# The prompt's output projection inside the last two cache steps, and the sample queries ahead of the sample keys

## The chip, the cores and the metric

One core of one Trainium2 chip. The metric is the device time of one execution in microseconds; the time before is the median of three runs. Everything is computed in float32.

## What is computed

One inference step of a small decoder for two groups of tokens that share all weights: a prompt of 256 tokens and 8 sample tokens (264 columns in all), width 1024, two layers. Layer 1 is a gated MLP mixer, layer 2 is attention; each is followed by a mixture of 16 experts of which every token uses two. The change touches only the attention layer and what leads over into the second mixture of experts:

```
q = rope(rms(rms_norm(x) @ w_q));  k, v = shared projection of x       # 8 heads of 128
prompt:  o = softmax(causal q k^T) v                                   # 256 tokens, per head
samples: per sample 8 cached pages of 128 rows in k and v,
         blocks of 2 pages; the block with the least mean score is dropped, own row added
x = x + o @ w_o
h = rms_norm(x); router logits = h @ [w_rg, w_re]; then the experts
```

## The kernel before

The residual stream lies transposed in SBUF as xT, 8 column blocks of 128 features by 264 tokens (256 of the prompt, then 8 of the samples). Weights and cache pages pass through a ring of 8 slots of 2 MB. Every engine has its own program, in order, and all waiting is by semaphores written out by hand; the order of the calls in each program is the schedule. SP issues all weight and page loads in one list, each behind a wait for the slot's last reader. The lists K_SLOT, V_SLOT, W_O and the expert slots (line 317 on) say which slot holds what; a stage that shares a slot waits for its last reader.

**Attention's head** (before the steps). TensorE multiplies the samples' 8 rows with w_q and w_k (sample_part, L1323: 4 strips of 32 columns of the array, added up by sample_sum, L1331), then projects the prompt in units of 128 tokens by 512 features (project, L1347). ScalarE copies and squares the samples, VectorE normalizes and rotates them (norm_samples, L1828), makes the own scores q.k of each sample (L1856 to L1858), and begins with the keys of sample 0. The queries of a sample are spread over 128 partitions by a product (queries, L1364), and keys(s, n), L1808, multiplies half a cached page (4 heads) by them, 16 page halves to a sample. Units of the prompt are normalized between page halves (norm_unit, L1840 on).

**Cache steps** s = 1 to 8. In step s VectorE does the keys of sample s (none in step 8) and, at fixed page halves n, the parts of the softmax of sample s - 1: block choice (`blocks`, from L1887 on), maxima, shift, row_sums, denominators, and at n = 0 the result of the step before. TensorE does, in this order: the turn of the maxima, the spread of the maxima (L1441), the row sums (L1453), the product of the page values (L1462, 16 products of 512 columns on 32 columns of the array), the result products (L1471), the next step's query spread (L1364), and open_step (L1417, plus the other query spread). ScalarE makes the exponentials and copies the value product.

Prompt heads are fitted into steps 5 to 8, two a step. A head is: prompt_logits on TensorE (L1394, L1395), prompt_max on VectorE (L1877 to L1882, on one score buffer s3), exp_prompt on ScalarE (L849), prompt_norm on VectorE, scale_prompt on ScalarE (L866), prompt_turn on TensorE (three transposes, L1403), keep_pT on ScalarE (L856), prompt_values on TensorE (L1410, L1411), keep_po on ScalarE (L860). In a step of before TensorE has the first head's values between the value product and the result products, and the second head's turn and values after the next query spread.

**Output projection and router** (after step 8). For each of 8 column blocks j, TensorE does 8 products of 264 columns (L1498), VectorE adds (L1962), ScalarE squares and scales by the gain (L682, L684), TensorE sums the squares and multiplies with the router weights (L944, L947) and turns the scaled block into rows (L957). Then follow the turn of the logits (L1116), the root (L692, L694), and the choice of experts. SP loads the first down weights after the value product of step 8 and the second gate weights after the whole projection:

```
load(0, GATE0[layer], gate, KT)          # after the value product of step 7
sp.wait_ge(s_made, 4 * NS)
load(0, UP0[layer], up, KT)
sp.wait_ge(pv_out, NS)
load(0, DOWN0[layer], down, FT)
sp.wait_ge(wo_out, KT)
load(1, GATE_ODD[layer], gate, KT)
sp.wait_ge(half_read, HALVES_FROM + 2 * layer + 1)
```

The last wait is for the first half of the first pair's gate products; all further expert weights come behind it.

## Time and profile before

| | |
|---|---|
| median of 3 runs | 1012.71 us (1012.09 to 1016.75) |
| the profiled execution, its own time | 1010.94 us |
| its span, first to last instruction | 1009.2 us |
| TensorE busy | 925.3 us, 92% |
| VectorE busy | 372.9 us, 37% |
| ScalarE busy | 159.9 us, 16% |
| mean granted TensorE clock | 0.955 of full speed |
| mean transfer rate | 324 GB/s |

PE is TensorE, DVE is VectorE, ACT is ScalarE, SP the engine whose queue issues the loads. L12 is line 12 of the kernel before. Matmuls are pipelined, so a busy TensorE is not one at its peak. A float32 product shows as two instructions, so a count of x16 of L1347 is eight products. A bracket behind a row names the idle time before it and what ended it.

### The profile page before, as it was taken

What the parts mean: (1) busy time and instruction counts of PE and PEld (TensorE: products, weight loads), DVE (VectorE), ACT (ScalarE), POOL (GpSimd) and SP (SyncE); (2) the same over time, 40 slices, a digit from 0 to 9 for tenths busy, and PEclk for the clock granted to TensorE, in tenths of its full rate; (3) what the DMA queues carried; (4) which work ended last, traced back from release to release, by engine and by line L of the source; (5) the groups of instructions that cost most, each with busy time, mean ns of one, the idle gap of its engine ahead of it and who ended that gap; (6) DMA issues with size and microseconds to landing.
All of it is one profiled execution on the core that took longest, in us unless ns stands there. A gap on an engine that the chain in (4) does not pass through costs nothing.

```text
span 1009.2 us, 12482 instructions
## 1 busy us (share of the span) xinstructions
PE 925.3 (92%) x4255; PEld 505.0 (50%) x4255; DVE 372.9 (37%) x1799; ACT 159.9 (16%) x402; POOL 40.8 (4%) x61
## 2 busy tenths in 40 slices
PE   6999999999999989987999989775999999989997
PEld 5888888763444433433344333333674444444333
DVE  2143541022222222214597756788112221222113
ACT  2102001022000000002323220223313000000001
POOL 3000110000000000000000000000000000000000
PEclk9999999999999999999999998766899999999999
DMA  9912648029999999999679999998817989999992
GB/s 360 383 57 93 209 146 332 1 112 412 391 393 419 423 423 421 419 412 392 242 255 342 403 335 400 411 410 350 347 41 277 418 319 422 425 421 418 421 417 77
DMA packets 62783, 326.75 MB, mean 324 GB/s; under 512 B 6188, under 2 KB 6412, under 8 KB 51832
## 3 DMA queue, kind: packets, MB, share of 16 engines
q1 hardware_dynamic: 57392, 312.56, 77.3%
q0 software_dynamic: 4432, 11.10, 3.5%
q10 hardware_dynamic: 896, 2.30, 0.6%
q8 instruction: 34, 0.56, 0.2%
q14 instruction: 29, 0.24, 0.1%
HBM read 323.10 MB, written 6.52 MB: 327 GB/s over the span
## 4 chain that ended last, share of the span: by engine, by line
PE 72%; DMA 13%; DVE 9%; SPq 3%; issue 2%; ACT 2%; ACTq 0%; DVEq 0%; POOLq 0%
PE bank L1202 16%; PE bank L1027 12%; DMA ring<-in_moe_w_gate 10%; PE bank L1234 8%; PE bank L1347 7%; PE bank L1081 6%; PE bank L1178 4%; DVE ring L1808 4%; PE bank L1498 3%; SPq L465 3%; PE bank L1462 2%; DMA h_rows<-arena 2%; PE bank L1364 2%; PE bank L1022 1%; PE bank L1323 1%
## 5 line engine op out<-in xcount | busy, mean ns | idle before, releaser
L1202 PE MATMUL bank<-ring,arena 128*64 128x512 f32 x1024 | 230.8, 604 | 17.0 <-DMA ring<-in_moe_w_gate 14.0
L1202 PEld LDWEIGHTS bank<-ring,arena 128*64 128x64 f32 x1024 | 76.7, 139 | 161.0 <-issue 159.6
L1027 PE MATMUL bank<-arena,ring 128*128 128x264 f32 x512 | 120.4, 393 | 0.1
L1234 PE MATMUL bank<-ring,arena 128*64 128x512 f32 x512 | 113.4, 595 | 2.0 <-ACT arena L761 2.0
L1808 DVE CUSTOM_DVE_ANT_0 ring<-ring,bank 128x128 f32<-128x128 f32 x512 | 110.8, 280 | 8.4 <-PE bank L1364 7.0
L1027 PEld LDWEIGHTS bank<-arena,ring 128*128 128x128 f32 x512 | 96.8, 192 | 16.4
L1712 DVE TENSOR_TENSOR xT<-xT,bank 128x264 f32<-128x264 f32 x128 | 54.2, 428 | 123.2 <-PE bank L1178 122.1
L1347 PE MATMUL bank<-ring,arena 128*128 128x512 f32 x192 | 93.1, 635 | 1.2 <-ACT arena L880 1.2
L1234 PEld LDWEIGHTS bank<-ring,arena 128*64 128x64 f32 x512 | 36.2, 137 | 67.6 <-issue 65.2
L1178 PE MATMUL bank<-arena 128*128 128x264 f32 x256 | 67.1, 399 | 1.8 <-ACT arena L766 1.7
L1347 PEld LDWEIGHTS bank<-ring,arena 128*128 128x128 f32 x192 | 37.2, 202 | 52.5 <-issue 49.5
L1178 PEld LDWEIGHTS bank<-arena 128*128 128x128 f32 x256 | 45.6, 189 | 33.1 <-issue 22.7
L1081 PE MATMUL bank<-arena,ring 128*128 128x264 f32 x256 | 58.1, 386 | 0.0
L1721 DVE TENSOR_TENSOR arena<-arena,bank 128x512 f32<-128x512 f32 x16 | 11.0, 688 | 124.6 <-PE bank L1202 124.6
L1081 PEld LDWEIGHTS bank<-arena,ring 128*128 128x128 f32 x256 | 48.2, 190 | 8.0
L1745 DVE COPY arena<-bank 128x512 f32<-128x512 f32 x16 | 11.1, 692 | 97.8 <-PE bank L1234 97.8
L1808 DVE DVE_READ_ACCUMULATOR2_ANT arena<- 128x1 f32 x512 | 41.4, 81 | 0.0
L761 ACT ACTIVATE arena<-bank 128x512 f32<-128x512 f32 x16 | 9.6, 597 | 170.2 <-PE bank L1215 170.2
L1462 PE MATMUL bank<-ring,arena 128*32 128x512 f32 x256 | 32.9, 658 | 0.0
L1498 PE MATMUL bank<-arena,ring 128*128 128x264 f32 x128 | 31.0, 400 | 0.5 <-issue 0.5
L759 ACT ACTIVATE arena<-bank 128x512 f32<-128x512 f32 x16 | 9.6, 597 | 123.7 <-PE bank L1202 123.7
L766 ACT ACTIVATE arena<-bank 128x512 f32<-128x512 f32 x16 | 9.6, 597 | 112.7 <-PE bank L1234 112.7
(255 smaller groups left out, 787.8 us busy)
## 6 DMA issues: line engine op xcount, KB each, us to landing
ring<-in_moe_w_gate SPq DMA_DIRECT2D x32, 2048.0 KB, 21.2
ring<-in_moe_w_up SPq DMA_DIRECT2D x28, 2048.0 KB, 18.1
ring<-in_moe_w_down SPq DMA_DIRECT2D x28, 2048.0 KB, 16.4
ring<-in_cache_k SPq DMA_DIRECT2D x64, 512.0 KB, 9.1
ring<-in_cache_v SPq DMA_DIRECT2D x64, 512.0 KB, 7.6
ring<-in_a_w_in SPq DMA_DIRECT2D x7, 2048.0 KB, 34.4
ring<-in_a_w_out SPq DMA_DIRECT2D x4, 2048.0 KB, 7.9
ring<-in_moe_w_up SPq DMA_DIRECT2D x8, 1024.0 KB, 9.6
```

Of the source, the lines that this page charges most:

```text
L465: sp.dma_start(slot(first + e, k), weights[bass.ds(2 * i + e, 1)].rearrange("e p k n -> (e p) k n"))\
L1027: return mm(bank[:, 0:T], slot(base + k // 2, 2)[:, k % 2, j * P:(j + 1) * P], hT[:, k, :], start=(k == 0), stop=(k == KT - 1))
L1081: last = mm(PB[j % 2][:, 0:T], slot(c // 4, 4)[:, c % 4, j * P:(j + 1) * P], vT[:, c, :], start=(c == 0), stop=(c == CT - 1))
L1178: last = mm(y_bank(i, j)[:, 0:T], dr[:, j, :], sT, start=True, stop=True)
L1202: last = mm(bank[64 * e:64 * e + 64, :], hg[:, int(odd), k, CAP * e:CAP * (e + 1)], slot(base + e, KT)[:, k, :], start=(k == 0), stop=(k = ...
L1234: last = mm(PB[4 + half][64 * e:64 * e + 64, :], heT[:, f, CAP * e:CAP * (e + 1)], slot(down[0] + e, FT)[:, f, 512 * half:512 * (half + 1) ...
L1347: last = mm(PB[u % 2][:, :], h[:, k, t * P:(t + 1) * P], slot(W_QKV[m][half], KT)[:, k, :], start=(k == 0), stop=(k == KT - 1))
L1364: mm(PB[6 + half][:, :], bc(ident[0:NS, s:s + 1], [NS, P]), q_s[0:NS, 512 * half:512 * (half + 1)], start=True, stop=True).then_inc(qb_out, 1)
L1462: last = mm(PB[4][32 * q:32 * q + 32, :], pe4[:, c, g, :], W[:, v_slot, (g % 4) * D + 512 * half:(g % 4) * D + 512 * (half + 1)], start=(g ...
L1498: last = mm(PB[j % 2][:, 0:T], slot(W_O[h // 4], 4)[:, h % 4, j * P:(j + 1) * P], aT[:, h, :], start=(h == 0), stop=(h == H - 1))
L1712: v.tensor_tensor(xT[:, j, :], xT[:, j, :], y_bank(i, j)[:, 0:T], ALU.add).then_inc(moe_done if isinstance(i, int) and i == NPAIR - 1 else ...
L1808: last = v.tensor_tensor_reduce(kb, kb, PB[6 + half][:, i * P:(i + 1) * P], 1.0, 0.0, ALU.mult, ALU.add, sc[:, c, g, h:h + 1])
```

## The change

It has two parts. The first puts four prompt heads into each of steps 5 and 6, with two score buffers (s3, p3 and their small tiles) that alternate, and moves the prompt's 256 columns of the output projection, with their sums and squares, into steps 7 and 8 as `attention_out(j)`, four column blocks a step. The samples' 8 columns are projected on their own after step 8, in strips as in the head, and have their own router products. The output weights and the value pages of sample 7 exchange their slots and their places in the load list, and the second gate's weights load ahead of the first down weights. The second part reorders the head: the samples' query sums go ahead of the second half of the key products, and the keys of sample 0 begin before the sample keys are normalized. row_bank, turn_h and the shape of the router's tail follow.

```
-PROMPT_HEADS = [(), (), (), (), (), (0, 1), (2, 3), (4, 5), (6, 7)]
+PROMPT_HEADS = [(), (), (), (), (), (0, 1, 2, 3), (4, 5, 6, 7), (), ()]
+WO_STEPS = (7, 8)
...
-        W_O = (1, 0)
+        W_O = (4, 5)
...
-        V_SLOT = [(0, 4), (6, 0), (6, 0), (4, 0), (7, 3), (1, 5), (3, 2), (4, 5)]
+        V_SLOT = [(0, 4), (6, 0), (6, 0), (4, 0), (7, 3), (1, 5), (3, 2), (1, 0)]
...
                 else:
                     sp.wait_ge(pv_out, NS)
-                load(0, DOWN0[layer], down, FT)
-                if layer == 1:
-                    sp.wait_ge(wo_out, KT)
-                load(1, GATE_ODD[layer], gate, KT)
+                    load(1, GATE_ODD[layer], gate, KT)
+                    sp.wait_ge(part_out, 4)
+                    load(0, DOWN0[layer], down, FT)
...
-                    (s_made, 26, load_v, 7, 0), (pv_out, 6, load_v, 7, 1),
-                    (pv_out, 6, load_w_o, 0, 0), (s_made, 28, load_w_o, 0, 1)):
+                    (s_made, 26, load_w_o, 0, 0), (pv_out, 6, load_w_o, 0, 1),
+                    (pv_out, 6, load_v, 7, 0), (s_made, 28, load_v, 7, 1)):
```

ScalarE:

```
             keep_parts(0, (PB[4], PB[5]))
+            square_samples(0, (PB[4], PB[5]))
             keep_parts(1, (PB[2], PB[3]))
-            square_samples(0, (PB[4], PB[5]))
             square_samples(1, (PB[2], PB[3]))
...
+                b = h % 2
                 act.wait_ge(ps_max, h + 1)
+                if h >= 2:
+                    act.wait_ge(pT_out, h - 1)
...
+            def square_prompt(j):
+
+                act.wait_ge(wo_added, j + 1)
+                nc.scalar.activation(sqM[:, j, 0:NP_TOK], xT[:, j, 0:NP_TOK], ACT.Square).then_inc(sq_made, 1)
+                nc.scalar.activation(hT[:, j, 0:NP_TOK], xT[:, j, 0:NP_TOK], ACT.Copy, scale=gains[:, G_M + 1, j:j + 1])\
+                    .then_inc(hx_made, 1)
...
                 if prompt:
                     exp_prompt(prompt[0])
+                    exp_prompt(prompt[1])
+                if s == 7:
+                    act.wait_ge(k_stored, 80)
+                    act.wait_ge(stored, 64)
+                    square_prompt(0)
+                    square_prompt(1)
+                elif s == 8:
+                    square_prompt(3)
+                    square_prompt(4)
+                    square_prompt(5)
...
                     scale_prompt(prompt[0])
                     keep_pT(prompt[0])
-                for h in prompt[1:]:
-                    exp_prompt(h)
+                    exp_prompt(prompt[2])
+                    keep_po(prompt[0])
+                    scale_prompt(prompt[1])
+                    exp_prompt(prompt[3])
...
                 if prompt:
-                    keep_po(prompt[0])
-                for h in prompt[1:]:
+                    keep_pT(prompt[1])
+                    keep_po(prompt[1])
+                for h in prompt[2:]:
                     scale_prompt(h)
                     keep_pT(h)
                     keep_po(h)
```

TensorE:

```
             sample_part(0, hq, 0, (PB[4], PB[5]))
-            sample_part(1, hk, KT, (PB[2], PB[3]))
+            sample_part(1, hk, KT, (PB[2], PB[3]), (0,))
             sample_sum(0, (PB[4], PB[5]))
+            sample_part(1, hk, KT, (PB[2], PB[3]), (1,))
+            project(0, first_half)
             sample_sum(1, (PB[2], PB[3]))
-            project(0, range(KT))
             pe.wait_ge(samp_made, 1)
             queries(0, 0)
             queries(0, 1)
+            project(0, second_half)
             project(1, range(KT))
             turn(0)
+            project(2, range(KT))
             pe.wait_ge(own_in, 1)
             mm(PB[5][:, 0:H * NS], ones[0:NS, :], ownx[0:NS, :, :].rearrange("p h s -> p (h s)"), start=True, stop=True)\
                 .then_inc(own_out, 1)
-            project(2, range(KT))
...
+            def attention_out(j):
+
+                if j == 0:
+                    pe.wait_ge(po_kept, H)
+                if j >= 2:
+                    pe.wait_ge(wo_added, j - 1)
+                for h in range(H):
+                    if j == 0 and h % 4 == 0:
+                        arrived(pe, "w_o", W_O[h // 4])
+                    last = mm(PB[j % 2][:, 0:NP_TOK], slot(W_O[h // 4], 4)[:, h % 4, j * P:(j + 1) * P], aT[:, h, 0:NP_TOK],
+                              start=(h == 0), stop=(h == H - 1))
+                last.then_inc(wo_out, 1)
+                if j:
+                    sum_and_route(1, sqM, j - 1)
...
                 if prompt:
                     prompt_logits(prompt[0])
+                if s in WO_STEPS:
+                    attention_out(4 * (s - WO_STEPS[0]))
                 pe.wait_ge(pm_made, s)
                 wait_for(pe, att_made, s - 1)
                 tr(PB[5][0:H, 128:256], pmx, ident).then_inc(pm_turned, 1)
+                if prompt:
+                    prompt_logits(prompt[1])
+                if s in WO_STEPS:
+                    attention_out(4 * (s - WO_STEPS[0]) + 1)
...
                 if prompt:
+                    prompt_logits(prompt[2])
                     prompt_turn(prompt[0])
-                for h in prompt[1:]:
-                    prompt_logits(h)
+                    prompt_values(prompt[0])
+                    prompt_logits(prompt[3])
+                if s in WO_STEPS:
+                    attention_out(4 * (s - WO_STEPS[0]) + 2)
                 pe.wait_ge(rs_made, s)
                 mm(PB[5][:, 264:272], ones, rsum, start=True, stop=True).then_inc(den_out, 1)
+                if s == NS:
+                    attention_out(KT - 1)
...
                 last.then_inc(pv_out, 1)
                 if prompt:
-                    prompt_values(prompt[0])
+                    prompt_turn(prompt[1])
+                    prompt_values(prompt[1])
+                    prompt_turn(prompt[2])
+                    prompt_values(prompt[2])
+                if s == WO_STEPS[0]:
+                    attention_out(3)
+                if s == NS:
+                    sum_and_route(1, sqM, KT - 1)
+                    pe.wait_ge(hx_made, HX + 2 * KT)
+                    turn_tile(0)
                 pe.wait_ge(ov_made, s)
                 pe.wait_ge(vec_own, s)
...
-                for h in prompt[1:]:
-                    prompt_turn(h)
-                    prompt_values(h)
                 if s < NS:
                     open_step(s + 1)
+                if prompt:
+                    prompt_turn(prompt[3])
+                    prompt_values(prompt[3])
+            pe.wait_ge(wo_added, KT)
+            turn_tile(1)
+            pe.wait_ge(lgT_made, 2)
+            turn_logits(0)
+            turn_logits(1)
             pe.wait_ge(att_made, NS + 1)
...
+                    last = mm(PB[4 + half][32 * c:32 * c + 32, :], aT[:, h, T - 32:T],
+                              slot(W_O[h // 4], 4)[:, c, 512 * half:512 * (half + 1)],
+                              start=(h < 4), stop=(h >= 4), tile_position=(0, 32 * c))
+            last.then_inc(part_out, 1)
+            pe.wait_ge(part_kept, 8)
             for j in range(KT):
...
+                last = mm(PB[1][:, 256 + NS * j:256 + NS * (j + 1)], parts[2][:, j // 4, (j % 4) * P:(j % 4 + 1) * P],
+                          const("sum4"), start=True, stop=True)
```

VectorE:

```
             norm_samples(0, (PB[4], PB[5]), q_s)
-            norm_samples(1, (PB[2], PB[3]), k_s)
...
             for n in range(2 * NPAGE):
                 keys(0, n)
+                if n == 0:
+                    norm_samples(1, (PB[2], PB[3]), k_s)
+                elif n == 10:
+                    own_scores()
...
-                after = {0: blocks, 3: maxima, 6: shift, 9: row_sums, 14: denominators} if s in UNIT_STEPS else \
-                    {0: blocks, 2: maxima, 4: shift, 6: row_sums, 12: denominators}
-
-                prompt_after = {1: (prompt_max, 0), 5: (prompt_norm, 0), 10: (prompt_max, 1), 13: (prompt_norm, 1)}
+                after = {0: blocks, 3: maxima, 6: shift, 9: row_sums, 14: denominators} if s in UNIT_STEPS + WO_STEPS else \
+                    {0: blocks, 2: maxima, 4: shift, 7: row_sums, 12: denominators}
+
+                prompt_after = {1: (prompt_max, 0), 3: (prompt_max, 1), 5: (prompt_norm, 0), 6: (prompt_max, 2),
+                                8: (prompt_norm, 1), 9: (prompt_max, 3), 11: (prompt_norm, 2), 14: (prompt_norm, 3)}
+                out_after = {7: {2: 0, 5: 1, 10: 2}, 8: {2: 4, 5: 5, 12: 6, 15: 7}}.get(s, {})
```

out_after holds the adds of the column blocks (add_out), at page half n of step 7 or 8; block 3 is added at the start of step 8.

## Rows read from the trace of the kernel before

**Rows 1.** Windows of 20 us: length, busy time of PE, PEld, DVE, ACT, POOL, clock, DMA.

```profile
660.00:680.00 20.00, 13.81 (x68) 7.90 (x68) 17.52 (x147) 6.18 (x18) 0.00 (x0) 0.67 1.03 409
...
740.00:760.00 20.00, 18.89 (x111) 13.82 (x110) 4.89 (x20) 6.50 (x16) 0.57 (x1) 1.00 0.32 119
```

**Rows 2.** A window of 30 us in the second mixture of experts.

```profile
940.00:970.00 30.00, 28.46 (x130) 11.58 (x128) 6.13 (x13) 2.39 (x4) 0.00 (x0) 0.96 1.02 423
```

**Rows 3.** Timeline of VectorE: the first instruction of the block choice, steps 5, 7, 8.

```profile
633.61 0.23 DVE L1887 TENSOR_REDUCE arena<-bank 128x32 f32<-128x64 f32 x1 [6.36 <-PE bank L1417]
...
678.43 0.23 DVE L1887 TENSOR_REDUCE arena<-bank 128x32 f32<-128x64 f32 x1 [1.83 <-PE bank L1417]
...
700.05 0.23 DVE L1887 TENSOR_REDUCE arena<-bank 128x32 f32<-128x64 f32 x1 [1.66 <-PE bank L1417]
```

**Rows 4.** Chain that ended last, in order of time: start, length, work; projection and router.

```profile
717.59 12.36 PE bank L1498 x48
729.94 0.34 PE bank L944
730.28 0.22 PE bank L947
...
730.98 3.56 PE bank L1498 x16
...
756.31 0.24 ACT rms_tok L694
```

**Rows 5.** The same chain in step 3: sample projection and result products.

```profile
582.13 3.64 PE bank L1323 x32
...
600.79 1.05 PE bank L1471 x8
```

**Rows 6.** The same chain in steps 5 to 7, TensorE.

```profile
643.19 0.90 PE bank L1403 x3
...
644.52 0.85 PE bank L1395 x2
...
645.60 5.18 PE bank L1462 x32
...
655.76 2.00 PE bank L1364 x2
...
676.42 1.22 PE bank L1410 x2
677.64 0.43 PE bank L1411 x2
```

**Rows 7.** ScalarE: two rows of the chain, then the timeline of one exponential.

```profile
642.34 0.81 ACT arena L866 x2
...
654.13 0.50 ACT arena L856
...
660.82 0.40 ACT L849 ACTIVATE arena<-arena 128x128 f32<-128x128 f32 x1 [4.80 <-DVE arena L1882]
...
661.62 0.19 ACT L849 ACTIVATION_READ_ACCUMULATOR arena<-arena 128x1 f32 x1
```

**Rows 8.** Timeline of VectorE: first and last instruction of step 5's first prompt maximum.

```profile
636.37 0.55 DVE L1877 TENSOR_TENSOR arena<-bank,consts 128x384 f32<-128x384 f32 x1
...
637.60 0.17 DVE L1882 TENSOR_SCALAR arena<-arena 128x2 f32<-128x2 f32 x1
```

**Rows 9.** Attention's head: timelines of VectorE and, in the fourth row, TensorE.

```profile
500.50 0.27 DVE L1808 CUSTOM_DVE_ANT_0 ring<-ring,bank 128x128 f32<-128x128 f32 x1
...
503.00 0.16 DVE L1840 RECIPROCAL arena<-arena 128x4 f32<-128x4 f32 x1
...
505.29 0.28 DVE L1808 CUSTOM_DVE_ANT_0 ring<-ring,bank 128x128 f32<-128x128 f32 x1
...
506.37 7.13 PE L1347 MATMUL bank<-ring,arena 128*128 128x512 f32 x16
...
521.90 0.29 DVE L1808 CUSTOM_DVE_ANT_0 ring<-ring,bank 128x128 f32<-128x128 f32 x1 [1.10 <-PE bank L1364]
```

More of the change, by code:

```diff
@@ L254, in program @@
         aT = region(2112, H, T)
-        s3 = region(0, 3 * P)
-        p3 = region(384, 3 * P)
+        s3, p3 = ([region(off, 3 * P) for off in two] for two in ((0, 1152), (384, 1536)))
         pT3 = region(768, 3 * P)
@@ L1112, in weights_of @@
                     return gate, (UP[l], f"up{l}", i), (DOWN[l], f"down{l}", i)
-                pe.wait_ge(lgT_made, l + 1)
-                for t, (t0, n) in enumerate(TILES):
-                    last = tr(PB[2][0:n, t * by_token:t * by_token + 32 + NGRP + NE], lgT[0:32 + NGRP + NE, t0:t0 + n],
-                              ident[0:32 + NGRP + NE, 0:32 + NGRP + NE])
-                last.then_inc(lg_out, 1)
+                if l == 0:
+                    pe.wait_ge(lgT_made, 1)
+                    for t in range(3):
+                        last = turn_logits(t)
+                    last.then_inc(lg_out, 1)
                 keep_clock(8)
@@ L1312, in _, with sample_part @@
             moe(0)
-            def sample_part(m, h, h_base, banks):
-                for half in range(2):
+            def sample_part(m, h, h_base, banks, halves=(0, 1)):
+                for half in halves:
                     arrived(pe, f"w_{m}", W_QKV[m][half])
@@ L1324, in sample_part @@
                                   start=(k < 4), stop=(k >= 4), tile_position=(0, 32 * c))
-                last.then_inc(part_out, 1)
+                if halves[-1] == 1:
+                    last.then_inc(part_out, 1)
             def sample_sum(m, banks):
@@ L1402, in prompt_turn @@
                 for b in range(3):
[L1403 removed]
+                    last = tr(PB[1][:, b * P:(b + 1) * P], p3[h % 2][:, b * P:(b + 1) * P], ident)
                 last.then_inc(pT_out, 1)
@@ new lines, in _ @@
+            last.then_inc(part_out, 1)
+            pe.wait_ge(part_kept, 8)
+            for j in range(KT):
+                last = mm(PB[1][:, 256 + NS * j:256 + NS * (j + 1)], parts[2][:, j // 4, (j % 4) * P:(j % 4 + 1) * P],
+                          const("sum4"), start=True, stop=True)
+            last.then_inc(wo_out, 1)
+            pe.wait_ge(wo_added, KT + 1)
+            for k in range(KT):
+                mm(PB[2][0:NS, 2 * by_token + 32:2 * by_token + 32 + NGRP + NE], xT[:, k, NP_TOK:T], wr[:, 1, k, :],
+                   start=(k == 0), stop=(k == KT - 1))
@@ L1508, in _ @@
+            pe.wait_ge(sq_made, 3 * KT + 1)
+            for k in range(KT):
+                last = mm(PB[2][0:NS, 2 * by_token:2 * by_token + 2], sqM[:, k, NP_TOK:T], ones[:, 0:2],
+                          start=(k == 0), stop=(k == KT - 1))
+            last.then_inc(lg_out, 1)
+            pe.wait_ge(att_made, NS + 2)
+            turn_tile(2).then_inc(hr_out, 1)
             moe(1)
```

151 lines of the change are left out of this document (88 added, 63 removed).

## The prediction

> **What bounds the kernel now.** The windows of 20 us come first [rows 1]. From 660 to 680 us, inside the cache steps, TensorE is busy for only 13.8 of 20 us at a mean granted clock of 0.67 (a mix of its two levels, 1.2 and 2.4 GHz), while the transfers run at 409 GB/s; from 740 to 760, in the output projection, TensorE is busy for 18.9 us at full clock and the transfers drop to 119 GB/s, since the weights still to come wait for ring slots. That is the idle room and the serial work which the change brings together. In the second mixture of experts the transfers are saturated again, 423 GB/s [rows 2]: from the moment when the first pair of experts frees its first slots, the same weights follow at the same rate in both kernels. Before and after that moment equally much is loaded (first gate, up and down, second gate), so I take the end to move one for one with the router.
>
> The third view is VectorE's order of time. The block choice marks a step's start: steps 5 and 6 together run from 633.61 to 678.43 (44.8 us, 22.4 each), step 7 to 700.05 (21.6) [rows 3]. The marks of 678.43 and 700.05 were released by TensorE (L1417), after VectorE had stood idle for 1.8 and 1.7 us. So a step's end already hangs on TensorE's order of work. From 700.05 to the router's root at 756.55 [rows 4] it is 56.5 us.
>
> **The saving, step 8 and the tail.** A column block of the projection is eight products, 3.56 us at the upper level, so 3.45 for 256 of 264 columns, and two products of L944 and L947, 0.56 [rows 4]: 4.0 a block. In the new step 8 TensorE does four blocks (16.0 us, and 0.6 for the short products between), the value product (16 products of the form of the sample projection, 3.64 [rows 5]), the last sums (0.56), eight transposes of the first tile (three take 0.90 at the lower level [rows 6], so eight 1.2 at the upper) and the four result products (1.05 [rows 5]): 23.1 us after the step's start. The second tile's transposes and the two turns of the logits hide VectorE's last two operations, to 24.7. Then the samples' projection 3.64, its copies (one of 384 columns takes 0.50 [rows 7], so 0.65 for 512), eight sums (four like them 1.05 [rows 5], so 2.1), the add 0.3, sixteen small products (0.13 to 0.26 each; I take 2.6), the roots 0.5: the router's root stands at 34.5 instead of 56.5. **Saving 22.0.** [...]
>
> **The price, steps 5 and 6.** Four heads a step instead of two. One head's maximum takes VectorE 1.4 us, 636.37 to 637.77 [rows 8]; a page half of keys is 0.83, since three lie between 500.50 and 503.00 [rows 9].
> 1. The value product of step 5 starts at 645.60, 12.0 us after the mark, and takes 5.2 [rows 3, 6]. Ahead of it now lie two more maxima and one more page half: 2 x 1.4 + 0.83 = 3.6. It ends at 20.8 instead of 17.2.
> 2. Between it and the result products TensorE now has the second and the third head. They are in order on TensorE, and each hands over to ScalarE twice: transposes 0.5, fourth head's exponential 1.0 (it needs the buffer that those transposes read), copy of the value product 0.6, copy 0.5, values 0.85, copy out 0.5, scaling 0.8, transposes 0.9, copy 0.5, values 1.65: 7.8 us. At the lower level the transposes take L1403's 0.90 and the values 1.22 + 0.43, L1410 and L1411 [rows 6]; on ScalarE a scaling takes 0.81, a copy 0.50, an exponential with its sums 1.0, from 660.82 to 661.81 [rows 7]. The first transposes and values I halve, because the value product has just raised the clock; the later ones stand in pauses: at 655.76, five microseconds after the value product that ended at 650.78, a query product already runs at the lower level.
> 3. Result products 1.05, the next step's query spread (2.0 at the lower level [rows 6]), the page half that needs it 0.83. The new mark stands at 20.8 + 7.8 + 3.9 = 32.5 us. VectorE's own work ends near 23, so it stands idle for some 8.
> 4. In step 6 TensorE still has the second query spread (2.0), the fourth head's transposes, copy and values (0.9 + 0.5 + 1.65) and the first scores (0.85 and half of it [rows 6]), of which 0.5 lies before the mark: the first maximum waits until 6.0 instead of 2.8 [rows 8]. 32.5 + 3.2 = 35.7.
>
> Together 68.2 instead of 44.8: **price 23.4**. With every one of these at the upper level (3.64, 0.45, 0.85 and 1.0 in place of 5.2, 0.9, 1.65 and 2.0, and no stall in step 6) it would be 28.7 a step, a price of 12.6; a VectorE-bound step would pay only 2 x (2 x 1.4 + 0.3) = 6.2.
>
> **Step 7.** The same leftovers of the eighth head end 5.1 us after the mark. The first block waits for them. The first 24 products of the old projection took 12.36 where three times the next eight's 3.56 is 10.7 [rows 4], so 1.7 for the rise of the clock: the first block, 3.45 + 1.7, ends at 10.2. VectorE reaches its add after two more page halves, at 3.7, and stands for 6.5 us; behind it wait its keys, the sample maximum and all that follows. TensorE then goes on with three blocks (12.0), the value product (3.64), the result products (1.05) and 1.4 of short ones: 28.3 instead of 21.6. **Price 6.7**; 2.8 with the clock up throughout (the leftovers by 2.8, the block in 3.45). That ScalarE's squares now stand ahead of the page exponential costs nothing: VectorE's adds come before the shift that the exponential waits for, and if not, at most one square and copy, two of rows 7's copies.
>
> **The moved loads.** On SP the 4.2 MB of the output weights go ahead of step 8's value pages. At 409 GB/s [rows 1] those land 10 us later, covered by steps that are longer; without the cover the step pays up to 10. The second gate's weights no longer wait for the projection, the first down weights wait for the samples' projection instead, hidden by the first pair's gate and up products. POOL issues nothing new, and is idle by 660 [rows 1], so the stores of keys and values that ScalarE now waits for in step 7 have been issued long before.
>
> **The head.** Nothing is removed there, only reordered, and TensorE works there without a gap; at 521.90 VectorE waits 1.10 for it [rows 9]. The own-score product now stands behind the third projection, which ends at 513.5 (506.37 plus 7.13). VectorE makes the own scores after eleven page halves and two unit norms, 500.50 + 9.1 + 2 x 2.3 (503.00 to 505.29) = 514.2 by the old order, and I add 1.0 for its two new waits, for the spread queries and the key norm, less its earlier start. TensorE stands for 0.7 to 1.7, and passes it on at 521.9. Between nothing and 2.3; **I take 2.0**.
>
> **Sum.** 23.4 + 6.7 + 2.0 - 22.0 = +10.1. The profiled execution took 1010.94 us (span 1009.2, 1.7 around it); the median of the runs shown, 1012.71, is 0.2% above. 1010.94 + 10.1 = **1021**.
>
> **A rule against this.** At 655.76 a query product takes 2.00, the lower level, with the engine waiting on others, and the projection from 730.98 on runs at the upper level [rows 4, 6]. The Trainium skill (TensorE: Matmul & The Clock Gate, "HAM oscillation — how this bites in real kernels") says that work strung together keeps the engine warm and waiting throttles it; by it the denser steps would run at the upper level, and the sum would be the first rival's. The trace agrees for dense projection work and not for chains that hand over to ScalarE.
>
> **Rivals.**
> 1. *The clock stays up in steps 5 to 7*, because there are twice as many prompt products a step: 12.6 + 2.8 - 22.0 and nothing at the head = -6.6, **1004**. For: steps with projections work at the upper level. Against: the values at 676.42, which took 1.65 in a chain such as the new one [rows 6]. It decides if the third head's values take under 1 us. 0.18.
> 2. *VectorE alone sets the steps*, the chain hidden behind its keys: 6.2, step 7 some 1 us shorter for lack of maxima, -22: **994**. Against: both marks in rows 3 that TensorE released. 0.12.
> 3. *Price and saving cancel*: step 5 at the lower level, steps 6 and 7 at the upper, 32.5 + 28.7 - 44.8 + 2.8 + 2.0 - 22.0 = -0.8, **1010**. This is also what shows if the weight stream of the experts hid the shift. 0.20.
> 4. *The forecast*, 1016 to 1029: above, the samples' part at the lower level (+3.6), the first block of step 7 wholly so (+1.7), the first transposes and values after the value products too (0.45 + 0.8 a step, +2.5); below, no cost at the head (-2.0) and no stall at step 6's first maximum (-3.2). 0.50.
>
> **Numbers.** Half a per cent, 5.1 us, is about what a measurement of this kernel can tell from no change. Slower 0.49 (the forecast but for 0.01); same 0.24 (rival 3, 0.03 of rival 1 and that 0.01); faster 0.27 (the rest of rival 1, and rival 2). The range, 1000 to 1029, leaves out rival 2 and the outermost of the others, some 0.2 in all; the forecast's own range stands above.
>
> **What would show it.** Right: marks of block choice some 32 and 36 us apart in steps 5 and 6, VectorE idle for 8 us before L1808 of the next step, released by the query product; values of the third head at 1.65; in step 7 an add that waits for six; the router's root 34 to 36 us after step 8's mark; the expert stage as long as before. Wrong: steps under 29 us, or a root that is early by over ten while the end does not move.

## The result, and the profile after

The changed kernel took **1019.0 us** (median of 20 runs, 1015.6 to 1023.3) beside 1011.1 for the kernel before on the same chip: ratio **1.0088**, 95% interval 1.0075 to 1.0101. It is slower by 0.9%: 7.9 us by the two medians, 8.9 by the ratio. The profiled execution took 1021.0 us with a span of 1019.3; that is 10.1 more than the span before, and the account below is of these two executions.

The first view is VectorE's order of time in the changed kernel. L1998 is the first instruction of the block choice, L1914 the keys, L2031 the add of a column block.

```profile
638.80 0.23 DVE L1998 TENSOR_REDUCE arena<-bank 128x32 f32<-128x64 f32 x1 [5.28 <-PE bank L1472]
...
670.44 0.29 DVE L1914 CUSTOM_DVE_ANT_0 ring<-ring,bank 128x128 f32<-128x128 f32 x1 [8.62 <-PE bank L1417]
...
671.35 0.22 DVE L1998 TENSOR_REDUCE arena<-bank 128x32 f32<-128x64 f32 x1
...
705.44 0.29 DVE L1914 CUSTOM_DVE_ANT_0 ring<-ring,bank 128x128 f32<-128x128 f32 x1 [8.43 <-PE bank L1417]
...
706.35 0.22 DVE L1998 TENSOR_REDUCE arena<-bank 128x32 f32<-128x64 f32 x1
...
717.02 0.42 DVE L2031 TENSOR_TENSOR xT<-xT,bank 128x256 f32<-128x256 f32 x1 [7.00 <-PE bank L1486]
...
735.13 0.22 DVE L1998 TENSOR_REDUCE arena<-bank 128x32 f32<-128x64 f32 x1
```

Read the marks by their distances: step 5 takes 32.55, step 6 35.00, step 7 28.78, where before [rows 3] steps 5 and 6 took 44.8 together and step 7 21.6. In brackets stands what the idle time before an instruction was spent on: in both long steps VectorE stands for over eight microseconds, and the query spread of TensorE (L1417) lets it go. The add in step 7 waits 7.00 for the first column block (L1486).

Windows of the changed kernel, columns as in [rows 1]:

```profile
660.00:680.00 20.00, 14.46 (x41) 8.72 (x41) 7.27 (x54) 6.14 (x19) 0.00 (x0) 0.66 0.93 370
...
940.00:970.00 30.00, 27.86 (x134) 12.41 (x134) 6.71 (x14) 2.98 (x5) 0.99 (x1) 1.00 1.01 421
```

Against [rows 1, 2]: TensorE is hardly busier in this window (14.5 of 20 us where it was 13.8), at the same mean clock, while VectorE falls from 17.5 to 7.3. The window holds the end of step 5 and the start of step 6; over the whole of step 5 TensorE is busy for 23.0 of 32.6 us and VectorE for 22.0, where before it was 14.8 and 19.4 of 22.2. Four heads were put in, and the engine that feeds the rest of the step stands still for a long stretch. The second expert stage streams as before, 421 GB/s.

The chain of waits, steps 5 and 6 (L1543 value product, L1458 transposes, L858 exponential, L933 copy of the value product, L865 copy, L1465 and L1466 values, L876 scaling, L1561 result products, L1417 query spread, L1990 the first maximum of step 6):

```profile
654.33 4.91 PE bank L1543 x32
659.24 0.49 PE bank L1458 x3
...
660.13 0.68 ACT arena L858 x3
660.80 0.48 ACT arena L933
...
661.71 0.70 PE bank L1465 x2
...
662.95 0.80 ACT arena L876 x2
...
663.79 0.90 PE bank L1458 x3
664.72 0.50 ACT arena L865
665.26 1.22 PE bank L1465 x2
666.48 0.43 PE bank L1466 x2
666.91 1.50 PE bank L1561 x8
668.40 2.00 PE bank L1417 x2
...
677.40 0.57 DVE arena L1990
```

Six times the chain changes between TensorE and ScalarE from the end of the value product (659.24) to the result products (666.91). From 663.79 on, three transposes take 0.90, the values of a head 1.22 + 0.43, a query spread 2.00: the lower clock level, in the middle of the step.

The end of the attention in the same view (L1589 samples' projection, L1600 and L1604 small products, L1187 gathers):

```profile
759.02 3.61 PE bank L1589 x32
...
765.67 0.56 PE bank L1600 x16
766.24 0.39 PE bank L1604 x16
...
772.50 5.99 PE bank L1187 x12
```

The router's root (L700 on ScalarE, 766.82 plus 0.24) stands 31.9 us behind the mark of step 8, where it was 56.5. The first expert products start at 780.41 and before at 771.18, 45.3 and 71.1 behind that mark.

At the attention's head, TensorE's order of time in the changed kernel (L1434 own-score product, L1400 units of the projection), a window of it behind the wait, and the unit at the same place in the order of time of the kernel before:

```profile
516.42 0.43 PE L1434 MATMUL bank<-arena,consts 8*128 8x64 f32 x2 [2.17 <-DVE arena L1965]
...
517.46 8.54 PE L1400 MATMUL bank<-ring,arena 128*128 128x512 f32 x16
```

```profile
517.00:520.00 3.00, 3.00 (x7) 1.47 (x6) 2.96 (x28) 0.60 (x1) 0.00 (x0) 0.51 1.03 418
```

```profile
513.78 7.03 PE L1347 MATMUL bank<-ring,arena 128*128 128x512 f32 x16
```

TensorE waits 2.17 for VectorE, and the unit behind the wait takes 8.54 instead of 7.03: the clock is at 0.51 for three microseconds of it.

**Where the 10.1 us lie**, from the marks of the two traces. The attention's first product starts 1.1 later, before anything that the change touches; in the twelve traces of this case it starts anywhere from 474.20 to 479.59. From there to the mark of step 1 it is 50.37 instead of 46.32: **+4.05**. From the mark of step 1 to that of step 5, 110.62 in both. Steps 5 and 6: +10.36 and +12.37, together **+22.7**; step 7 **+7.2**. From step 8's mark to the first expert products **-25.9**. From there to the end 238.9 instead of 238.0: **+0.9**.

### The profile page after: what moved, and what is told of

Its sections match the earlier page's. It is cut to its first block, busy times and chain, and to the rows that moved or that the text cites. A ratio compares the mean times of both kernels' runs of the same rounds, so it can differ in the third digit from the quotient of the medians.

```text
span 1019.3 us, 12642 instructions
## 1 busy us (share of the span) xinstructions
PE 938.5 (92%) x4334; PEld 514.1 (50%) x4334; DVE 374.3 (37%) x1802; ACT 159.4 (16%) x404; POOL 40.8 (4%) x61
## 4 chain that ended last, share of the span: by engine, by line
PE 71%; DMA 12%; DVE 10%; SPq 3%; ACT 2%; issue 2%; ACTq 0%; POOLq 0%; DVEq 0%
PE bank L1254 16%; PE bank L1079 12%; DMA ring<-in_moe_w_gate 9%; PE bank L1286 8%; PE bank L1133 6%; PE bank L1400 5%; DVE ring L1914 4%; PE bank L1230 4%; PE bank L1486 3%; SPq L465 3%; PE bank L1543 2%; DMA h_rows<-arena 2%; PE bank L1417 2%; PE bank L1074 1%; PE bank L1375 1%
## 5 line engine op out<-in xcount | busy, mean ns | idle before, releaser
L1254 PE MATMUL bank<-ring,arena 128*64 128x512 f32 x1024 | 231.1, 605 | 17.9 <-DMA ring<-in_moe_w_gate 14.8
L1914 DVE CUSTOM_DVE_ANT_0 ring<-ring,bank 128x128 f32<-128x128 f32 x512 | 111.5, 280 | 29.0 <-PE bank L1417 27.6
L1079 PE MATMUL bank<-arena,ring 128*128 128x264 f32 x512 | 121.1, 395 | 0.1
L1079 PEld LDWEIGHTS bank<-arena,ring 128*128 128x128 f32 x512 | 97.2, 193 | 16.6
L1400 PE MATMUL bank<-ring,arena 128*128 128x512 f32 x192 | 94.8, 645 | 1.2 <-ACT arena L907 1.2
L1400 PEld LDWEIGHTS bank<-ring,arena 128*128 128x128 f32 x192 | 37.8, 206 | 52.9 <-issue 50.1
L1230 PEld LDWEIGHTS bank<-arena 128*128 128x128 f32 x256 | 45.6, 189 | 33.1 <-issue 22.7
L1133 PE MATMUL bank<-arena,ring 128*128 128x264 f32 x256 | 58.1, 386 | 0.0
L1133 PEld LDWEIGHTS bank<-arena,ring 128*128 128x128 f32 x256 | 48.2, 190 | 8.0
L1851 DVE COPY arena<-bank 128x512 f32<-128x512 f32 x16 | 11.1, 692 | 97.8 <-PE bank L1286 97.8
L1914 DVE DVE_READ_ACCUMULATOR2_ANT arena<- 128x1 f32 x512 | 41.3, 81 | 0.0
L767 ACT ACTIVATE arena<-bank 128x512 f32<-128x512 f32 x16 | 9.6, 597 | 170.3 <-PE bank L1267 170.3
L1486 PE MATMUL bank<-arena,ring 128*128 128x256 f32 x128 | 31.1, 399 | 0.5 <-ACT arena L869 0.5
L1543 PE MATMUL bank<-ring,arena 128*32 128x512 f32 x256 | 31.3, 627 | 0.0
L765 ACT ACTIVATE arena<-bank 128x512 f32<-128x512 f32 x16 | 9.6, 597 | 124.8 <-PE bank L1254 124.8
L1486 PEld LDWEIGHTS bank<-arena,ring 128*128 128x128 f32 x128 | 24.9, 200 | 5.1 <-issue 0.8
```

The costliest lines, as they stand in the source:

```text
L1079: return mm(bank[:, 0:T], slot(base + k // 2, 2)[:, k % 2, j * P:(j + 1) * P], hT[:, k, :], start=(k == 0), stop=(k == KT - 1))
L1133: last = mm(PB[j % 2][:, 0:T], slot(c // 4, 4)[:, c % 4, j * P:(j + 1) * P], vT[:, c, :], start=(c == 0), stop=(c == CT - 1))
L1230: last = mm(y_bank(i, j)[:, 0:T], dr[:, j, :], sT, start=True, stop=True)
L1254: last = mm(bank[64 * e:64 * e + 64, :], hg[:, int(odd), k, CAP * e:CAP * (e + 1)], slot(base + e, KT)[:, k, :], start=(k == 0), stop=(k = ...
L1400: last = mm(PB[u % 2][:, :], h[:, k, t * P:(t + 1) * P], slot(W_QKV[m][half], KT)[:, k, :], start=(k == 0), stop=(k == KT - 1))
L1486: last = mm(PB[j % 2][:, 0:NP_TOK], slot(W_O[h // 4], 4)[:, h % 4, j * P:(j + 1) * P], aT[:, h, 0:NP_TOK], start=(h == 0), stop=(h == H - 1))
```

## The experiments

My theory: the price of four heads is the serial chain behind the value product, made longer by the clock that falls in its pauses; the saving at the tail is real and smaller than that price; the head loses by a wait. Rivals: the two parts of the change disturb each other; the hand-overs alone or the clock alone is the price; the column blocks save nothing where they are.

**The two parts, each alone.** In e1_prompt_part the head is put back, here TensorE's part of it (ScalarE's square and VectorE's norm and own scores go back as well):

```
-            sample_part(1, hk, KT, (PB[2], PB[3]), (0,))
+            sample_part(1, hk, KT, (PB[2], PB[3]))
             sample_sum(0, (PB[4], PB[5]))
-            sample_part(1, hk, KT, (PB[2], PB[3]), (1,))
-            project(0, first_half)
             sample_sum(1, (PB[2], PB[3]))
+            project(0, range(KT))
...
-            project(0, second_half)
...
-            project(2, range(KT))
             pe.wait_ge(own_in, 1)
...
+            project(2, range(KT))
```

> The prompt's part alone, the head as before. My theory: the reordered head costs 4.0 us in the trace of the changed kernel (49.3 us from the first sample product to step 1's first keys, 45.2 before), so this is 4 us faster than the changed kernel, 0.4 to 0.5% slower than before; the head takes 45.2 us again, steps 5 and 6 stay near 32.5 and 35, step 7 near 28.8. Rival (the head is neutral, the prompt part makes all of it): as slow as the changed kernel, 0.9%.

In e2_head_part the same lines are changed the other way in the kernel before, and nothing else.

> The head's part alone, on the kernel before. My theory: 4 us slower than before (0.4%), the own-score product waiting some 2 us and the third unit's successor at the lower clock level behind it. Rival (the earlier keys pay later in steps 1 to 4, and the head's 4 us are made up): no change. Rival that the reorder does what its description suggests: faster than before.

Measured: 1015.3, ratio 1.0047 (1.0030 to 1.0065), and 1014.5, ratio 1.0031 (1.0008 to 1.0055). The sum, 0.78%, agrees with the 0.88% of both. With the old head, steps 5 to 7 take 31.3, 35.9 and 29.3, 30.0 more than before, as in the changed kernel (29.9). The new head alone has the same wait (2.18) and a unit of 8.66 behind it; steps 5 to 7 stay at 22.2, 23.3 and 21.5. The parts add up.

**The head without its wait.** e3_own_late moves the own-score product behind the fourth unit and the second query spread:

```
             project(2, range(KT))
-            pe.wait_ge(own_in, 1)
-            mm(PB[5][:, 0:H * NS], ones[0:NS, :], ...).then_inc(own_out, 1)
             turn(1)
...
             queries(1, 1)
+            pe.wait_ge(own_in, 1)
+            mm(PB[5][:, 0:H * NS], ones[0:NS, :], ...).then_inc(own_out, 1)
             turn(2)
```

> The changed kernel with the own-score product behind the fourth unit and the query spread, so that TensorE waits for nothing there. My theory: the wait of 2.2 us and the slow unit (8.5 instead of 7.1) both go, the head takes 45.5 to 46, some 3.5 us faster than the changed kernel, 0.5% slower than before. Rival (VectorE's two new waits set the head): no gain on the changed kernel.

Measured: 1013.3, ratio 1.0021 (1.0004 to 1.0038). TensorE's order of time in e3_own_late (L1438 the own-score product):

```profile
509.99 7.03 PE L1400 MATMUL bank<-ring,arena 128*128 128x512 f32 x16
...
517.91 0.33 PE L1438 MATMUL bank<-arena,consts 8*128 8x64 f32 x2
```

No wait stands in front of the product, and the unit takes 7.03: without the wait the slow unit is gone as well. The head takes 45.10 to the mark of step 1, below the 46.32 of before, and the time fell by 5.7 in the medians and 6.8 by the ratios, instead of the 3.5 expected. Is the new order worth something by itself, then? e10_head_own_late has this head alone on the kernel before:

> The kernel before with the head of the change alone, but with the own-score product behind the fourth unit and the second query spread: e2_head_part (ratio 1.0031, its head 4.2 us longer than before) without its wait. Theory 1 (the new head order, once nothing waits in it, is worth what the profiles show: e3_own_late's and e8_short_own_late's heads are 0.7 to 1.2 us shorter than before's): 1010, ratio 0.999. Theory 2 (it is worth some 2.7 us, as the ratios of e3_own_late against e1_prompt_part and of e8_short_own_late against e7_best say): 1008, ratio 0.9975. Rival (a reorder of the head is worth nothing): ratio 1.000.

Measured: 1012.0, ratio 1.0016 (0.9994 to 1.0037); its head takes 46.00. So the rival holds: the new order of the head, freed of its wait, is worth nothing that can be measured, and what e3_own_late gained beyond the wait I put down to variation between executions. The traces bear that out in part: of the 8.6 us between the spans of the changed kernel and of e3_own_late, 3.6 lie ahead of the attention's first product (477.81 and 474.20), which no edit touches.

**A shorter chain.** e4_short_chain leaves every product and every operation of ScalarE, and changes their order in steps 5 and 6: the second head's transposes stand ahead of the value product, the next step's query spread inside the chain, the fourth head's transposes between the block choice's product and the second query spread, and ScalarE's copy and scaling come earlier.

```
                     prompt_logits(prompt[3])
+                    prompt_turn(prompt[1])
...
                 if prompt:
-                    prompt_turn(prompt[1])
                     prompt_values(prompt[1])
                     prompt_turn(prompt[2])
+                    pe.wait_ge(s_made, 4 * s + 3)
+                    queries(s + 1, (s + 1) % 2)
                     prompt_values(prompt[2])
...
-                if s < NS:
+                if prompt:
+                    open_step(s + 1, lambda: prompt_turn(prompt[3]))
+                    prompt_values(prompt[3])
+                elif s < NS:
                     open_step(s + 1)
-                if prompt:
-                    prompt_turn(prompt[3])
-                    prompt_values(prompt[3])
```

> The changed kernel with the same work in steps 5 and 6, but the second head's transposes and their copy, and the third head's scaling, ahead of or beside the value product, and the next query spread between the third head's transposes and values. VectorE's work is the same. My theory (the chain between TensorE and ScalarE behind the value product sets the steps): steps 5 and 6 take 27.3 and 30 instead of 32.5 and 35, 10 to 11 us faster than the changed kernel, 0.1 to 0.3% faster than before. Rival (VectorE's extra work sets them): no gain, 0.9% slower than before. Rival (the weight stream of the experts takes it back): steps shorter, end unmoved.

Measured: 1001.8, ratio 0.9904 (0.9873 to 0.9935). Steps 5 to 7 take 24.9, 27.7 and 26.5, 17.2 less than in the changed kernel. Its chain of waits in step 5 (L1547 value product, L1467 values, L1419 query spread):

```profile
653.43 4.42 PE bank L1547 x32
657.85 0.63 PE bank L1467 x2
...
659.03 1.05 PE bank L1419 x2
660.08 0.63 PE bank L1467 x2
...
662.99 2.00 PE bank L1419 x2
```

The second head's values (0.63) and the first query spread (1.05 in place of 2.00) follow the value product with no hand-over to ScalarE between, and the third head's values behind them take 0.63 in place of 1.22: all at the upper level. Between 640 and 710 us VectorE's keys wait 0.9 for the query spread where they waited 17.1. The gain is above what I expected (steps of 27 and 30), since the shorter chain is also faster: in step 5 the new mark, at 662.03, comes before the products of the lower level, of which the second spread (2.00) is one. The chain is the price; how it is split between hand-overs and clock, this run does not say.

**The clock alone.** e6_fill leaves the changed kernel's order as it is and adds 16 products in each of steps 5 and 6, in TensorE's pauses behind the value product. They write to a free part of the bank of the scores, hence the wait for the fourth head's maximum.

```
                     prompt_turn(prompt[1])
+                    pe.wait_ge(ps_max, prompt[3] + 1)
+                    fill(8)
                     prompt_values(prompt[1])
+                    fill(4)
                     prompt_turn(prompt[2])
+                    fill(2)
                     prompt_values(prompt[2])
...
                     prompt_turn(prompt[3])
+                    fill(2)
                     prompt_values(prompt[3])
```

> The changed kernel with 16 further products of 128 columns in each of steps 5 and 6, in TensorE's pauses behind the value product (8, 4, 2 and 2, ahead of the second, third and fourth heads' values); nothing uses what they compute. They are there to keep TensorE busy while it waits for ScalarE. Theory (the stretch behind the value product is long for its hand-overs, but also because the granted clock falls to its lower level in the pauses): the clock stays at the upper level, the result and query products take 1.0 instead of 2.0, the values 0.85 less in all, VectorE's wait for the queries falls from 8.5 to about 5, and steps 5 and 6 shorten by 3 to 5 us each: 1010 to 1013 (ratio 1.000 to 1.004). Rival (hand-overs alone, the clock has no share): the products only fill the pauses and the time is 1019 (ratio 1.008), or longer by what they themselves take beyond the pauses.

Measured: 1009.4, ratio 0.9967 (0.9939 to 0.9996), 9.6 less than the changed kernel in the medians (12.2 by the ratios), with more work in it, and just below what was expected. Windows of e6_fill behind the value product, and of the changed kernel in the same stretch:

```profile
660.00:664.00 4.00, 3.53 (x28) 3.10 (x27) 0.98 (x9) 2.38 (x7) 0.00 (x0) 1.00 1.02 404
664.00:668.00 4.00, 3.87 (x21) 2.69 (x21) 0.63 (x7) 1.56 (x4) 0.00 (x0) 1.00 1.01 401
```

```profile
660.00:664.00 4.00, 1.13 (x5) 0.89 (x6) 1.27 (x13) 2.73 (x9) 0.00 (x0) 0.98 1.03 409
664.00:668.00 4.00, 3.42 (x14) 2.84 (x14) 0.00 (x0) 1.55 (x4) 0.00 (x0) 0.50 1.02 407
```

TensorE's busy time from 660 to 664 goes from 1.13 to 3.53 of 4 us, and from 664 on the clock is 1.00 where it was 0.50. The chain of waits in e6_fill (L1465 values, L1570 result products, L1417 query spread, L1486 the first column block):

```profile
650.79 1.22 PE bank L1465 x2
...
665.49 0.79 PE bank L1570 x8
666.28 1.05 PE bank L1417 x2
...
701.03 3.73 PE bank L1486 x16
```

What stood at the lower level behind the value product takes about half as long, up to the first column block in step 7 (3.73; 5.43 in the changed kernel), and steps 5 to 7 take 29.9, 28.9 and 25.8: 11.8 less than in the changed kernel. So of the 29.9 that these steps lost, some 12 are the clock behind the value product, and 18.1 remain. Those are not all hand-overs: ahead of the value product nothing was added, and there the level is the lower one in e6_fill too (1.22 at 650.79). No run here shows what the clock costs in that part of the steps.

TensorE's order of time behind the value product, in the changed kernel and in e6_fill:

```profile
661.71 0.70 PE L1465 MATMUL bank<-arena 128*128 128x256 f32 x2 [1.99 <-ACT arena L865]
...
663.79 0.89 PE L1458 MATMUL bank<-consts,arena 128*128 128x128 f32 x3 [1.16 <-ACT arena L876]
```

```profile
661.37 0.70 PE L1465 MATMUL bank<-arena 128*128 128x256 f32 x2 [0.21 <-ACT arena L865]
...
663.44 0.55 PE L1458 MATMUL bank<-consts,arena 128*128 128x128 f32 x3 [0.27 <-ACT arena L876]
```

In the changed kernel TensorE waits 1.99 and 1.16 us for ScalarE, and the transposes behind the second wait stand at the lower level (0.89); in e6_fill it waits 0.21 and 0.27, and they stand at the upper one (0.55). The Trainium skill (TensorE: Matmul & The Clock Gate, "HAM oscillation — how this bites in real kernels") has it, for waits on transfers, that waiting throttles the engine. These two kernels agree, for waits on ScalarE.

**The column blocks back at the end.** e5_wo_behind keeps the four heads a step and puts all eight blocks, their squares and adds behind step 8:

```
-                if s in WO_STEPS:
-                    attention_out(4 * (s - WO_STEPS[0]))
...
+            for j in range(KT):
+                attention_out(j)
+            sum_and_route(1, sqM, KT - 1)
+            pe.wait_ge(hx_made, HX + 2 * KT)
+            turn_tile(0)
             pe.wait_ge(wo_added, KT)
```

> The changed kernel with the same prompt attention (four heads in each of steps 5 and 6) but the prompt's eight projection blocks, their squares and adds behind step 8, where the kernel before has them; the samples' own projection stays a product of its own. Theory (what the blocks cost inside steps 7 and 8 is less than what they save behind them): steps 5 and 6 stay at 32.5 and 35, step 7 falls from 28.8 to about 20.5 and step 8 by about 9, and eight blocks of 3.6 (upper clock level) to 5.4, some 30 to 35 us, stand between the last value product and the sample projection: net about +14, so 1033 (ratio 1.020 to 1.025). Rival (the blocks in steps 7 and 8 cost there as much as they save): net 0, 1019 (ratio 1.009).

Measured: 1032.0, ratio 1.0198 (1.0159 to 1.0238). Its chain of waits (L1476 the first two column blocks), and the root in ScalarE's order of time:

```profile
737.38 7.01 PE bank L1476 x32
```

```profile
781.12 0.24 ACT L700 ACTIVATE rms_tok<-bank,eps 8x1 f32<-8x1 f32 x1
```

Steps 5 and 6 are the same (32.3, 34.9), step 7 falls to 19.35, and the root stands 56.8 behind the mark of step 8, where it was 56.5 before the change. Against the changed kernel: 9.4 saved in step 7, 24.9 lost behind the mark, and 13.0 lost in the medians (11.1 by the ratios). So the blocks inside the steps do save, some 11 to 15 us, and that is less than the 22.7 which the four heads cost in steps 5 and 6.

**The best version.** Two kernels with the short chain, one with the old head, one with the changed head and the late own-score product:

> The kernel with the shorter chain in steps 5 and 6 (e4_short_chain: 1001.8) and with the head as it was before (sample queries behind the keys' load, the own-score product ahead of the third unit). Theory (head and prompt parts add up, the head costs 4.0): 997.8, ratio 0.986 to 0.987 against before. Rival (the steps of the cache are bound by the weight and cache streams once the chain is short, so an earlier start of the attention is lost again): 1001 to 1002, ratio 0.990.

> The kernel with the shorter chain in steps 5 and 6 and the changed head, but with the own-score product behind the fourth unit and the second query spread, where what it waits for is long done (e3_own_late's edit). Theory 1 (only the wait and the lower clock behind it cost anything at the head, and the rest of the new head order is free): head as short as before, 997 to 998, as e7_best. Theory 2 (the new order of the head gains by itself about 2.5 us once the wait is gone, as e3_own_late's ratio against the changed kernel, 6.7 us, says beside the 4.0 that the head lost): 995, ratio 0.984. Rival (e3_own_late's gain beyond 4.0 was variation between runs): 999 to 1002, ratio 0.988 to 0.990.

Measured: e7_best 997.6, ratio 0.9852 (0.9820 to 0.9883); e8_short_own_late **994.7**, ratio 0.9834 (0.9794 to 0.9874). The intervals lie over each other, so which head is the better one isn't shown here. The time of e8_short_own_late is the one that its second theory gave, a head order that gains by itself; e10_head_own_late does not bear that theory out, and after it I would expect no difference. Both beat the kernel before and the changed one. Can the clock still give something there? e9_short_fill adds products like those of e6_fill to e8_short_own_late:

```
                     prompt_turn(prompt[2])
+                    pe.wait_ge(ps_max, prompt[3] + 1)
+                    fill(4)
                     pe.wait_ge(s_made, 4 * s + 3)
                     queries(s + 1, (s + 1) % 2)
...
-                    open_step(s + 1, lambda: prompt_turn(prompt[3]))
+                    open_step(s + 1, lambda: (prompt_turn(prompt[3]), fill(4)))
                     prompt_values(prompt[3])
+                    if s == WO_STEPS[0] - 1:
+                        fill(4)
```

> e8_short_own_late with 8 further products of 128 columns behind the value product of each of steps 5 and 6, and 4 more ahead of step 7's first projection block; nothing uses what they compute. In e8_short_own_late the clock still falls back at 658 us, behind the first query spread, and the first block of step 7 takes 5.4 at the lower level. Theory (what is left of the chain is long for the clock alone): the clock stays at the upper level there, step 6's first maximum comes 1 to 2 us earlier, the block takes 3.7, and the time is 3 to 4 us shorter: 991, ratio 0.980. Rival (VectorE's own work sets what is left of steps 5 and 6): only the block's 1.7 is gained: 993, ratio 0.982; or the added products lie in the chain themselves, and it is 995 (0.984).

Measured: 996.5, ratio 0.9881 (0.9845 to 0.9918): no gain where 991 was expected, and near the last of the rivals. Its chain of waits (L1498 the added products, L1467 values, L1489 a column block):

```profile
652.05 0.89 PE bank L1498 x8
...
658.49 0.63 PE bank L1467 x2
...
687.26 3.46 PE bank L1489 x16
```

The clock did stay up: the third head's values behind the second query spread, at 658.49, take 0.63 (0.88 in e8_short_own_late), and step 7's block 3.46 instead of 5.41. But there are no pauses left to fill, so the added products stand in the chain with 0.89 each time, and steps 5 to 7 take 78.3 together instead of 76.3. Not all of these 2.0 are theirs: ahead of the first of them, step 5's value product took 4.03 instead of 3.57, and the transposes before it 0.78 instead of 0.46.

## Why the prediction came out

It said 1021; the profiled execution took 1021.0 and the median 1019.0. The mechanism held in steps 5 to 7; that the total came out to the tenth is luck, as the terms show. Point by point:

- **Steps 5 and 6** (32.5 and 35.7, price 23.4): 32.55 and 35.00, price 22.7. The steps of the working show in the chain: the value product ends 20.4 behind the mark of step 5 (20.8), the stretch to the result products takes 7.7 (7.8), the third head's values take 1.65, the first maximum of step 6 starts 6.05 behind its mark (6.0), VectorE stands for 8.6 (some 8). e4_short_chain and e6_fill show that the chain and its clock are the cause and not merely beside it.
- **Step 7** (price 6.7): 7.2. The add waits 7.00 (6.5), and the first block takes 5.43, near the 5.15 of the sum; wholly at the lower level, as the upper end of the range had it, it would have taken 6.9. In e5_wo_behind the step without blocks takes 19.35, 2.3 less than before the change, and it has no prompt heads either; four blocks add 9.4.
- **The tail** (22.0): mis-sized, 25.9. The root stands at 31.9 and not at 34.5: the samples' projection starts 23.9 behind the mark (24.7), and the sixteen small products for which I took 2.6, 0.13 to 0.26 each, took 0.56 + 0.39, 0.06 each. Another 1.3 lies behind the root: the six gather products took 5.99 at the upper level, and 7.56 in the kernel before, where the clock was lower (0.68 from 760 to 764). The 3.6 in the upper end of the range, for the samples' part at the lower level, no run shows: the samples' projection took 3.61, its upper level, and in all the kernels that keep the blocks in steps 7 and 8 the root stands 31.9 behind the mark.
- **The head** (2.0): mis-sized, 4.05. The step "TensorE stands for 0.7 to 1.7, and passes it on" failed: in its first half by a little, for the wait was 2.17, and in its second outright, for 4.05 were passed on. VectorE's own scores came when the working says (516.36; less the later start of 1.1 that is its 515.2). Not in the sum was what stands behind it: the unit 1.5 longer at the fallen clock, and some 0.4 in the short products. e3_own_late and e10_head_own_late take the wait away, and both go.
- **The moved loads** (nothing): in the trace after no engine waits for a transfer between 640 and 770 us.
- **The end moves one for one with the router**: held. From the root to the end it is 252.2, where it was 252.7: the 1.3 less up to the first expert products, and 0.9 more behind them.
- **The rivals.** The first (clock up in steps 5 to 7) did not happen. Its price was near: with the clock held up behind the value product, e6_fill pays 18.1 in these steps where it had 12.6 + 2.8. The second (VectorE alone sets the steps) gave 994, and e8_short_own_late took 994.7, but only in steps 5 and 6 for something like its reason: there the short chain pays 5.0 where the rival had 6.2. Step 7 takes 26.5 where it had some 20.6, and the tail saves more than its 22, so that the totals agree is chance. The third fell with the marks.

The two mis-sized terms, 3.9 too little saved and 2.1 too little paid, and the 1.1 and 0.9 that lie outside the change, cancel to the predicted 10.1. The total is better than its terms, and by the ratio of all runs the change costs 8.9.

## What to carry to other kernels

Work that fits into an engine's idle time by its busy share is not free if it comes as a chain that changes engines at each link: lay out the links between the last long product and the next step's first need, and move whatever doesn't depend on the chain into it, or ahead of it. A clock that falls in the chain's pauses lengthens it a second time; fill pauses with products only where there are some, since in a chain without pauses the added products are the cost. A wait is priced with what runs behind it, not by its own length.

## What was not expected of the hardware

The clock also fell where TensorE hardly waited. Windows of e8_short_own_late behind the value product of step 5:

```profile
654.00:656.00 2.00, 2.00 (x13) 1.31 (x11) 2.00 (x22) 0.59 (x3) 0.00 (x0) 1.00 1.02 412
656.00:658.00 2.00, 1.91 (x11) 1.09 (x10) 1.57 (x11) 1.16 (x3) 0.00 (x0) 1.00 1.02 408
658.00:660.00 2.00, 2.00 (x8) 1.63 (x8) 1.44 (x12) 0.34 (x1) 0.00 (x0) 0.64 1.03 412
```

It was busy for 3.91 of the 4 us from 654 to 658, with query spreads of 8 rows, products of two columns and short values, and in the next two the clock was already 0.64 in the mean; with the added products, in e9_short_fill, it stayed at 1.00 there. What the Trainium skill (TensorE: Matmul & The Clock Gate, "HAM oscillation — how this bites in real kernels") says of waiting does not cover these rows, and the rows decide: here the engine was busy, and the level fell all the same. Why stays open.

Nor is the level at one place the same in every kernel. The same four products, the last half unit ahead of step 5's block choice, in the chains of waits of e7_best and e8_short_own_late (L1402):

```profile
628.28 3.63 PE bank L1402 x8
```

```profile
625.57 6.47 PE bank L1402 x8
```

The upper level throughout, and hardly at all, in kernels that up to there differ in the head alone. With the query spread ahead of them (1.05 and 1.56) that makes step 4 last 23.5 and 26.9. Such 3.4 us between two profiles are as large as the differences that the last experiments looked for (e7_best against e8_short_own_late, 2.9 in the medians); why it falls out one way or the other stays open too.
